# The even layer's output projection, taken out of its own stage and put between the heads of the prompt attention, into the preparation of the samples, and into the modulation

## Chip, cores, metric

One NeuronCore of a Trainium2 chip runs the whole kernel. The metric is the device time of one execution in microseconds. TensorE does the matmuls, VectorE, ScalarE and POOL (GpSimd) work elementwise, and SP (SyncE) issues most of the transfers between DRAM and on-chip memory.

## The reference

The program is one inference step of a decoder trunk of two layers, for a prompt of 1024 tokens and 8 sample tokens, with a model width of 1024, in f32. The part that matters here is the even layer and what follows it:

```python
xp, xs = x_prompt, x_sample
hp = modulate(xp, g_norm_mix[0], mp[0], mp[1])      # RMS norm, scale, shift
# even mixer: attention over the best 256 keys of each query, and a gated short convolution
o_a = dsa_core(q, qi, wi, t_pos, kidx, gather_kv, rel_bias, n_keep)
y_b, conv_state = short_conv(cg * xin, zero_buf, conv_w, conv_b)
out = jnp.concatenate([o_a, bg * y_b], axis=-1) @ w_out      # (1024, 1024) @ (1024, 1024)
xp = xp + mp[2] * op                                         # op, osm: out of prompt and samples
xs = xs + ms[2] * osm
xp = xp + mp[5] * moe_ffn(modulate(xp, g_norm_ffn[0], mp[3], mp[4]), ...)
```

`mp[2]` is one gate row of 1024 numbers for the whole prompt; each sample has a gate row of its own.

## The kernel before

The prompt is cut into eight tiles of 128 rows. `G["x"]` holds the residual stream on chip, eight prompt tiles and a ninth with the 8 sample rows. The program is a series of stages; each is a block in which every engine has a list of its own, and blocks are separated by barriers of all engines. Within a block, engines wait for each other by semaphores. The order of the work is written out by hand, as loops over tiles and steps.

The stages around the change are, in order: `stage_project` (input projection in six chunks of 438 columns, results written to the DRAM array `z_even`; SP's queue also carries other loads), `stage_even_prompt` (attention and convolution of the prompt), `stage_even_sample` (the same for the samples: a preparation with norms and transposes, then the logits over the cache, the key choice, the attention and the concatenation), `stage_residual_project` (output projection, times gate, plus x), and `stage_modulate` (norm, scale and shift of the sum, its transposes, the router's scores), called by `moe_sublayer`.

`stage_even_prompt` runs through periods p = 0 to 8 of 11 steps each. In period p the eight heads of tile p-1 are attended to; at the same time VectorE chooses the 256 best keys of each query of tile p, from tile 2 on, bit by bit (three rounds in each step, L1062 to L1065), and tile p+1 is prepared (norms, transposes, and from tile 2 on four index products, in steps 3, 5, 7 and 9). In step k, TensorE computes the logits of head k, transposes the probabilities of head k-1 and multiplies those of head k-2 with the values. The values of head k-2 wait until VectorE has scaled the output of head k-3 (`o_scaled`), since there is one bank `o_ps`. VectorE takes the logits of head k together with the bias that POOL made (`largest`, L1010), ScalarE takes their exponentials. Transposes of keys and queries, the index products and the transposes of the finished rows go through one bank, `side_ps`: TensorE waits for `side_read` before it fills it, ScalarE for `side_filled` before it empties it. POOL makes the biases of the heads (L976, L977) and, in between, the convolution in pieces (`conv`, L1217 to L1235). SP loads the next rows and the convolution's inputs.

## Time and profile before

| | us |
|---|---|
| median of 3 runs (lowest, highest) | 4928.4 (4923.9, 4934.8) |
| the profiled execution: time, span | 4923.7, 4921.9 |
| TensorE busy | 3652.9 (74% of the span) |
| VectorE, ScalarE, POOL busy | 1789.0, 885.8, 593.3 |
| prompt attention, from period 1 to its end | 506 to 1074.8 |
| stage of the output projection, even layer | 1293.3 to 1423.6 |
| modulation behind it | 1423.6 to 1476.8 |

The span is the time from the first to the last instruction of the core. Times of instructions count from its start. The profile tells for each engine when an instruction ran, and how long the engine sat idle before it and for whom.
### The profile page before, as it was taken

To read this page: it belongs to the slowest core of one execution; us is meant where nothing else is said; L and a number is where in the kernel's file an instruction comes from. 1 tells how busy PE (TensorE), PEld (TensorE's weight loads), DVE (VectorE), ACT (ScalarE), POOL (GpSimd) and SP (SyncE) were. 2 spreads that over 40 slices of the span, in tenths; PEclk is the share of its full clock that TensorE was granted. 3 is DMA by queue.
4 is the path that set the end of the run, shared out by engine and by line. 5 is a ranking of instruction groups with operands and counts; after the bars stand their busy time and mean duration, and the time that the engine had idled before them with its cause. 6 is when DMAs were issued, how large, how long until landed. Compare 5 with 4: busy or idle time off the path is not lost. (4 is left out here: it accounts for less than half of the span.)

```text
span 4921.9 us, 47118 instructions
## 1 busy us (share of the span) xinstructions
PE 3652.9 (74%) x15047; PEld 2147.6 (44%) x15048; DVE 1789.0 (36%) x3970; ACT 885.8 (18%) x1625; POOL 593.3 (12%) x813
## 2 busy tenths in 40 slices
PE   5997566754577999499969999154788657499995
PEld 2343333442233444244448887143566423244442
DVE  2000688854332111320046664424554321411113
ACT  1000322221010000110023332013444310100001
POOL 0000422232000000100021111022211110000001
PEclk8999555666788999799979988575788868799997
DMA  6662210002117964312120000141000031476463
GB/s 232 235 206 95 69 42 21 16 29 79 41 49 291 323 235 145 109 66 80 52 76 16 31 31 1 42 108 31 18 15 5 36 108 41 163 278 217 169 217 139
DMA packets 219220, 511.53 MB, mean 104 GB/s; under 512 B 30545, under 2 KB 87722, under 8 KB 212109
## 3 DMA queue, kind: packets, MB, share of 16 engines
q1 hardware_dynamic: 194752, 431.15, 25.5%
q0 software_dynamic: 16768, 52.57, 3.2%
q10 hardware_dynamic: 7504, 25.35, 1.3%
q8 instruction: 104, 1.70, 0.1%
q14 instruction: 92, 0.75, 0.1%
HBM read 440.26 MB, written 80.87 MB: 106 GB/s over the span
## 5 line engine op out<-in xcount | busy, mean ns | idle before, releaser
L785 PE MATMUL z_ps<-w_cols,featT 128*128 128x438 f32 (+1 forms) x1664 | 635.8, 539 | 3.6 <-PEq L114 3.6
L785 PEld LDWEIGHTS z_ps<-w_cols,featT 128*128 128x128 f32 x1664 | 313.3, 191 | 330.3 <-issue 330.3
L2356 PE MATMUL g_ps<-wg,xT 128*128 x736 | 327.5, 598 | 1.7 <-ACT xT L2385 0.8
L2373 PE MATMUL y_ps<-wd,hT 128*128 x736 | 326.8, 597 | 1.3
L2356 PE MATMUL u_ps<-wu,xT 128*128 x736 | 323.4, 592 | 0.0
L812 DVE COPY z_cols<-z_ps 128x438 f32<-128x438 f32 (+1 forms) x52 | 32.1, 617 | 658.0 <-PE z_ps L785 546.8
L2413 DVE TENSOR_TENSOR hid<-sg,u_ps 128x512 f32<-128x512 f32 x46 | 31.6, 686 | 608.1 <-PE u_ps L2356 608.1
L1025 ACT ACTIVATE lg<-lg,nmax 128x128 f32<-128x128 f32 (+7 forms) x192 | 143.7, 748 | 521.0 <-DVE nmax L1010 520.7
L993 PE MATMUL t_ps<-ident,lg 128*128 128x128 f32 x816 | 154.9, 324 | 106.8 <-ACT probT L1032 66.7
L877 PE MATMUL mix_ps<-w_out_cols,featT 128*128 128x512 f32 x512 | 222.6, 595 | 0.0
L2356 PEld LDWEIGHTS g_ps<-wg,xT 128*128 128x128 f32 x736 | 141.2, 192 | 180.0 <-issue 180.0
L2356 PEld LDWEIGHTS u_ps<-wu,xT 128*128 128x128 f32 x736 | 139.8, 190 | 176.0 <-issue 176.0
L2373 PEld LDWEIGHTS y_ps<-wd,hT 128*128 128x128 f32 x736 | 136.0, 190 | 164.9 <-issue 164.9
L1010 DVE CUSTOM_DVE_ANT_0 lg<-lg_ps,biased 128x128 f32<-128x128 f32 (+7 forms) x192 | 139.0, 724 | 183.9 <-PE lg_ps L984 168.0
L993 PEld LDWEIGHTS t_ps<-ident,lg 128*128 128x128 f32 x816 | 116.6, 168 | 182.1 <-ACT lg L1025 130.2
L1062 DVE TENSOR_SCALAR_CACHE_REDUCE top_flag<-top_signed,top_guess 128x384 f32<-128x384 f32 (+5 forms) x186 | 175.8, 945 | 5.6
L1001 PE MATMUL o_ps<-V,probT 128*128 128x64 f32 x576 | 109.4, 358 | 75.3 <-DVE cat L1435 75.2
L617 PE MATMUL hT_ps<-ident,h_tile 128*128 128x128 f32 (+1 forms) x288 | 54.3, 352 | 136.1 <-DVE h_tile L585 131.8
L877 PEld LDWEIGHTS mix_ps<-w_out_cols,featT 128*128 128x128 f32 x512 | 97.0, 191 | 127.4 <-issue 125.7
L828 ACT COPY z_cols<-z_ps 128x438 f32<-128x438 f32 (+1 forms) x52 | 27.4, 527 | 668.5 <-PE z_ps L785 668.5
L2421 DVE COPY y_rows<-y_ps 128x512 f32<-128x512 f32 x46 | 31.8, 692 | 310.6 <-PE y_ps L2373 310.6
L1001 PEld LDWEIGHTS o_ps<-V,probT 128*128 128x128 f32 x576 | 104.8, 273 | 83.8 <-issue 82.3
(737 smaller groups left out, 5640.9 us busy)
## 6 DMA issues: line engine op xcount, KB each, us to landing
wg<-in_w_expert_gate SPq DMA_DIRECT2D x32, 2048.0 KB, 8.3
wu<-in_w_expert_up SPq DMA_DIRECT2D x32, 2048.0 KB
wd<-in_w_expert_down SPq DMA_DIRECT2D x32, 2048.0 KB
w_ada_later<-in_w_ada SPq DMA_DIRECT2D x40, 1024.0 KB, 5.4
y_slots<-y_rows ACTq DMA_DIRECT2D x46, 512.0 KB, 8.0
cx<-z_even SPq DMA_DIRECT2D x24, 512.0 KB, 4.7
w_cols<-in_o_w_in SPq DMA_DIRECT2D x12, 886.0 KB, 7.0
z_odd<-z_cols SPq DMA_DIRECT2D x48, 221.5 KB
```

What stands on the lines that cost most here:

```text
L617: last = pe.transpose(hT_ps[t % RING][:, k, 0:rows], h[t % RING][0:rows, k * P:(k + 1) * P], G["ident"][0:rows, 0:rows])
L785: last = pe.matmul(acc[q % 4][:, 0:n], featT[:, k, m * P:(m + 1) * P], w[i % 2][:, k, 0:n], start=(k == 0), stop=(k == KC - 1))
L812: dve.tensor_copy(out[i % 2][:, m, 0:n], acc[q % 4][:, 0:n]).then_inc(copied_dve, 1)
L877: last = pe.matmul(acc[q % 4][:, :], featT[:, k, m * P:(m + 1) * P], w[half][:, k, :], start=(k == 0), stop=(k == KC - 1))
L993: last = pe.transpose(self.t_ps[:, j, :], self.lg[n % 2][:, j * P:(j + 1) * P], ident[:, :])
L1001: last = pe.matmul(self.o_ps[:, :], self.probT[n % 2][:, j, :], v, start=(j == 0), stop=(j == len(values) - 1))
L1010: dve.tensor_tensor_reduce(self.lg[n % 2][:, 0:width], self.lg_ps[n % 2][:, 0:width], self.biased[n % 2][:, P:P + width], -1.0, 3e38, ALU. ...
L1025: act.activation(self.lg[n % 2][:, 0:width], self.lg[n % 2][:, 0:width], ACT.Exp, bias=self.nmax[:, n % 2:n % 2 + 1], scale=-1.0, accum_ou ...
L1062: step(dve.tensor_scalar(self.flag[:, 0:n], self.sign[:, 0:n], now[:, :].bitcast(F32), 0.0, ALU.is_ge, ALU.add, accum_out=self.count[:, :] ...
L2356: last = pe.matmul(ps[:, :], xT[:, j, :], wt[:, ring, j, :].rearrange("p one f -> p (one f)"), start=(j == 0), stop=(j == KC - 1))
L2373: last = pe.matmul(y_ps[:, cols], hT[:, f, :], X.down[:, ring, f, cols] .rearrange("p one f -> p (one f)"), start=(f == 0), stop=(f == FC ...
L2421: dve.tensor_copy(y[:, 0:512], y_ps[:, 0:512]).then_inc(y_dve, 1)
```

## The change

`MixedRows` computes x + features @ (w_out * gate) for a tile of the prompt in quarters of 256 columns: eight matmuls of features and one of the identity with the rows of x, summed in the same bank. The weights lie in the place of the prompt's x: they are loaded over it near the end of `stage_project`, and POOL multiplies them with the gate in the first pass of its loop (period 1). The rows of x come from DRAM again, tile by tile, ScalarE copies the sum over them, and SP stores them to a new DRAM array `x_mid`. Tiles 0 to 6 are done in periods 2 to 8, the quarters in steps 1, 4, 6 and 8 (`BESIDE`), through the bank `side_ps`; tile 7 is done in the first block of `stage_even_sample`, with four banks of its own. While the samples' keys are chosen, SP loads all eight tiles back from `x_mid`. The stage of the output projection is gone in the even layer. The 8 sample rows are projected by `SampleOut` inside the modulation that follows: its loads go out on ScalarE's queue, and the ninth tile's squares, root and modulation come after its sums. The odd layer is as before.

```diff
+    TURNED = 2 if sample is not None else RING
+    GROUPS = ((0, 3), (3, 6), (6, 8), (8, 9)) if sample is not None else ((0, 3), (3, 6), (6, 9))
...
+                    if g == 3:
+                        act.wait_ge(sample.added, 2)
...
-                for t in range(6, NM):
-                    one(t)
+                if sample is None:
+                    for t in range(6, NM):
+                        one(t)
+                else:
+                    step = InOrder(dve)
+                    sample.S.prepare(dve, G, G["smp_feat"])
+                    sample.add(dve, step, 0)
+                    one(6)
+                    sample.add(dve, step, 1)
+                    root_inputs(3)
+                    one(7)
+                    inverse(3)
+                    one(8)
...
+                    if sample is not None and t in (4, 5):
+                        sample.fold(pe, t - 4)
+                    if sample is not None and t in (3, 4):
+                        sample.sum(pe, t - 3)
...
+                    if w_out is not None and i == NCH - 2:
+                        sp.dma_start(G["x"][:, 0:TILES, :], w_out.rearrange("(k p) n -> p k n", p=P)).then_inc(w_out_loaded, 16)
...
+class MixedRows:
+    WIDE = 256
+    PARTS = D // WIDE
+    def __init__(self, nc, c, G, source, tiles):
+        self.w = G["x"][:, 0:TILES, :]
+        self.ident, self.featT = G["ident"], G["featT"]
+        self.source, self.dst, self.tiles = source, G["x_mid"], tiles
+        self.rows = tile_of(nc, c, "mixed_rows", [P, D])
+        self.sems = signals(nc, c, "out_gate_loaded w_gated mixed_loaded mixed_ready mixed_stored")
+        self.gate_loaded, self.gated, self.loaded, self.ready, self.stored = self.sems
+    def load_gate(self, sp, G, layer):
+        sp.dma_start(self.rows[:, :], G["mod"][0, layer, 2 * D:3 * D].partition_broadcast(P)).then_inc(self.gate_loaded, 16)
+    def scale(self, pool, k):
+        if k == 0:
+            pool.wait_ge(self.gate_loaded, 16)
+        pool.tensor_tensor(self.w[:, k, :], self.w[:, k, :], self.rows[:, :], ALU.mult).then_inc(self.gated, 1)
+    def load(self, sp, i):
+        at = self.tiles[i] * P
+        if i:
+            sp.wait_ge(self.stored, 16 * i)
+        sp.dma_start(self.rows[:, :], self.source[at:at + P, :]).then_inc(self.loaded, 16)
+    def store(self, sp, i):
+        at = self.tiles[i] * P
+        sp.wait_ge(self.ready, self.PARTS * (i + 1))
+        sp.dma_start(self.dst[at:at + P, :], self.rows[:, :]).then_inc(self.stored, 16)
+    def sum(self, pe, ps, i, j):
+        if j == 0:
+            pe.wait_ge(self.loaded, 16 * (i + 1))
+        m, cols = self.tiles[i], slice(j * self.WIDE, (j + 1) * self.WIDE)
+        for k in range(KC):
+            pe.matmul(ps, self.featT[:, k, m * P:(m + 1) * P], self.w[:, k, cols], start=(k == 0), stop=False)
+        return pe.matmul(ps, self.ident[:, :], self.rows[:, cols], start=False, stop=True)
+    def take(self, act, ps, i, j):
+        act.copy(self.rows[:, j * self.WIDE:(j + 1) * self.WIDE], ps).then_inc(self.ready, 1)
+        act.wait_ge(self.ready, self.PARTS * i + j + 1)
+class SampleOut:
+    def __init__(self, nc, c, G, w_dram):
+        self.x = G["x"]
+        self.view = w_dram.rearrange("(k p) n -> p k n", p=P)
+        self.w = [tile_of(nc, c, f"w_out_cols{i}", [P, KC, 512]) for i in range(2)]
+        self.gate = tile_of(nc, c, "gate_rows", [NB, D])
+        self.gated = tile_of(nc, c, "gated_rows", [NB, 512])
+        self.S = SampleStrips(nc, c, sums=1, parts=1)
+        self.own = signals(nc, c, "out_loaded0 out_loaded1 out_gate_loaded s_gated s_added")
+        self.loaded, (self.gate_loaded, self.s_gated, self.added) = self.own[0:2], self.own[2:]
+        self.sems = self.own + self.S.sems
+    def load(self, act, G, layer):
+        act.dma_start(self.gate[:, :], G["mod"][1:1 + NB, layer, 2 * D:3 * D]).then_inc(self.gate_loaded, 16)
+        for half in range(2):
+            act.dma_start(self.w[half][:, :, :], self.view[:, :, half * 512:(half + 1) * 512]).then_inc(self.loaded[half], 16)
+    def sum(self, pe, half):
+        pe.wait_ge(self.loaded[half], 16)
+        self.S.sum_parts(pe, half, self.w[half], 512)
+    def fold(self, pe, half):
+        self.S.fold_parts(pe, half, 512, self.s_gated)
+    def add(self, dve, step, half):
+        cols = slice(half * 512, (half + 1) * 512)
+        if half == 0:
+            dve.wait_ge(self.gate_loaded, 16)
+        dve.wait_ge(self.S.summed, half + 1)
+        step(dve.tensor_tensor(self.gated[:, :], self.S.sum_ps[0][:, :], self.gate[:, cols], ALU.mult), self.s_gated)
+        step(dve.tensor_tensor(self.x[0:NB, TILES, cols], self.x[0:NB, TILES, cols], self.gated[:, :], ALU.add), self.added)
...
+        BESIDE = {1: 0, 4: 1, 6: 2, 8: 3}
...
+                    if t == 2:
+                        sp.wait_ge(X.gated, KC)
+                    if t >= 3:
+                        X.store(sp, t - 3)
+                    if t >= 2:
+                        X.load(sp, t - 2)
...
+                X.store(sp, TILES - 3)
+                X.load(sp, TILES - 2)
+                X.store(sp, TILES - 2)
+                sp.wait_ge(X.stored, 16 * (TILES - 1))
...
+                        if u == 0:
+                            X.scale(pool, h)
...
+                def mixed(i, j):
+                    filled()
+                    X.take(act, side[:, 0:X.WIDE], i, j)
+                    act.sem_inc(side_read, 1)
...
+                        if p >= 2 and k - 1 in BESIDE:
+                            mixed(p - 2, BESIDE[k - 1])
...
+                def mixed(i, j):
+                    if i == 0 and j == 0:
+                        pe.wait_ge(X.gated, KC)
+                    pe.wait_ge(cat_copied, 2 * i + 2)
+                    free_side()
+                    X.sum(pe, side[:, 0:X.WIDE], i, j).then_inc(side_filled, 1)
...
+                        if p >= 2 and k in BESIDE:
+                            mixed(p - 2, BESIDE[k])
...
+            X = MixedRows(nc, c2, G, G["x_prompt"][0], range(TILES - 1, TILES))
...
+                    for j in range(X.PARTS):
+                        act.wait_ge(x_summed, j + 1)
+                        X.take(act, x_ps[j][:, 0:X.WIDE], 0, j)
...
+                    for j in range(2):
+                        X.sum(pe, x_ps[j][:, 0:X.WIDE], 0, j).then_inc(x_summed, 1)
...
+                    for j in range(2, X.PARTS):
+                        X.sum(pe, x_ps[j][:, 0:X.WIDE], 0, j).then_inc(x_summed, 1)
...
+                    sp.dma_start(G["x"][:, 0:TILES, :], G["x_mid"].rearrange("(t p) d -> p t d", p=P)).then_inc(x_back, 16)
+                    sp.wait_ge(x_back, 16)
...
-            stage_residual_project(nc, G, 0, G["e_w_out"][0], 2)
-        moe_sublayer(nc, G, 0)
+        moe_sublayer(nc, G, 0, G["e_w_out"][0])
```

On TensorE, in period 2 of the prompt attention (heads of tile 1), these rows stand before the change. `lg_ps` are logits, `t_ps` the transposed probabilities, `o_ps` the outputs of a head, `side_ps` the shared bank.

```order
L993 MATMUL t_ps<-ident,lg_1921 128x128 x2
L1001 MATMUL o_ps<-V,probT_1926 128x64 x2
L1352 MATMUL side_ps<-KiT,qiT 128x512
L984 MATMUL lg_ps_1917<-KT,qTz_1897 128x256
L993 MATMUL t_ps<-ident,lg_1922 128x128 x2
L1001 MATMUL o_ps<-V,probT_1925 128x64 x2
L984 MATMUL lg_ps_1918<-KT,qTz_1897 128x256
```

After the change the same place reads:

```order
L1113 MATMUL t_ps<-ident,lg_1925 128x128 x2
L1121 MATMUL o_ps<-V,probT_1930 128x64 x2
L1495 MATMUL side_ps<-KiT,qiT 128x512
L1104 MATMUL lg_ps_1921<-KT,qTz_1901 128x256
L1113 MATMUL t_ps<-ident,lg_1926 128x128 x2
L1121 MATMUL o_ps<-V,probT_1929 128x64 x2
L983 MATMUL side_ps<-x,featT 128x256 x8
L984 MATMUL side_ps<-mixed_rows,ident 128x256
L1104 MATMUL lg_ps_1922<-KT,qTz_1901 128x256
```

The quarter (L983, L984) stands between the values of one head and the logits of the head after next.

On POOL, in period 1, between the biases (`biased`) and the pieces of the convolution (`cx`), before:

```order
L1221 TENSOR_TENSOR cx_1887<-cx_1887 128x512
L1222 TENSOR_TENSOR cx_1887<-cx_1887,cw 128x512
L977 TENSOR_TENSOR biased_1924<-causal_bank,near_bias 128x256
L1224 TENSOR_TENSOR cx_1886<-cx_1886,cw 128x512
L977 TENSOR_TENSOR biased_1923<-causal_bank,near_bias 128x256
```

and after the change:

```order
L1355 TENSOR_TENSOR cx_1891<-cx_1891 128x512
L1356 TENSOR_TENSOR cx_1891<-cx_1891,cw 128x512
L965 TENSOR_TENSOR x<-x,mixed_rows 128x1024
L1097 TENSOR_TENSOR biased_1928<-causal_bank,near_bias 128x256
L1358 TENSOR_TENSOR cx_1890<-cx_1890,cw 128x512
L965 TENSOR_TENSOR x<-x,mixed_rows 128x1024
L1097 TENSOR_TENSOR biased_1927<-causal_bank,near_bias 128x256
```

One product of weights and gate (L965) stands ahead of every bias from head 1 on.

On TensorE, in the modulation behind the even layer, the transposes of a tile (`hT_ps`) and the router's sums and folds (`r_part_ps`, `r_l_ps`) take turns before the change:

```order
L1994 MATMUL r_part_ps<-featT_ffn,w_router_sb 32x128 x8
L617 MATMUL hT_ps_10117<-ident,h_tile_10111 128x128 x8
L2008 MATMUL r_l_ps<-r_fold,r_part_sum 128x16
L1994 MATMUL r_part_ps<-featT_ffn,w_router_sb 32x128 x8
L617 MATMUL hT_ps_10118<-ident,h_tile_10112 128x128 x8
```

After the change the sample rows' sums (`smp_part_ps`) and folds (`smp_ps`) stand among them:

```order
L2162 MATMUL r_part_ps<-featT_ffn,w_router_sb 32x128 x8
L700 MATMUL smp_part_ps_10315<-w_out_cols_10307,smp_T 32x512 x8
L644 MATMUL hT_ps_10326<-ident,h_tile_10321 128x128 x8
L2176 MATMUL r_l_ps<-r_fold,r_part_sum 128x16
L2162 MATMUL r_part_ps<-featT_ffn,w_router_sb 32x128 x8
L717 MATMUL smp_ps_10316<-smp_part_10313,smp_fold 8x512
L700 MATMUL smp_part_ps_10315<-w_out_cols_10308,smp_T 32x512 x8
L644 MATMUL hT_ps_10327<-ident,h_tile_10322 128x128 x8
```

The first sum comes ahead of the transposes of tile 4, the second ahead of those of tile 5.

## Rows read from the trace of the kernel before

**Rows 1.** Busy us (instructions) of each engine by stretch; clock, DMA share, GB/s.

```profile
core 0: us, PE busy (x) PEld busy (x) DVE busy (x) ACT busy (x) POOL busy (x), PEclk, DMA share, GB/s
506.00:535.00 29.00, 16.61 (x49) 10.61 (x48) 13.09 (x40) 13.48 (x39) 19.82 (x20) 0.50 0.35 123
535.00:1026.50 491.50, 315.96 (x976) 197.87 (x976) 425.53 (x1109) 123.37 (x252) 124.36 (x118) 0.58 0.09 32
1026.50:1074.80 48.30, 37.12 (x224) 28.76 (x224) 12.91 (x32) 18.40 (x26) 20.25 (x20) 0.82 0.00 0
1074.80:1095.60 20.80, 0.96 (x10) 0.87 (x10) 11.74 (x17) 1.49 (x2) 12.38 (x14) 0.50 0.05 12
1180.00:1268.00 88.00, 4.79 (x10) 1.39 (x8) 66.48 (x147) 2.35 (x3) 0.00 (x0) 0.50 0.02 5
1293.30:1423.60 130.30, 118.73 (x292) 49.86 (x292) 25.75 (x41) 1.17 (x2) 0.32 (x1) 0.95 0.10 37
1423.60:1476.80 53.20, 22.36 (x234) 17.27 (x234) 25.12 (x26) 22.58 (x43) 1.33 (x7) 0.69 0.32 112
```

**Rows 2.** Timeline (start, us, engine, line, out<-in, idle before) of the output projection's start.

```profile
1301.64 3.64 PE L667 MATMUL smp_part_ps<-w_out_cols,smp_T 128*32 128x512 f32 x16 [9.27 <-DMA w_out_cols<-in_e_w_out]
```

**Rows 3.** Costliest group of that stage: busy us, mean ns, idle before.

```profile
L877 PE MATMUL mix_ps<-w_out_cols,featT 128*128 128x512 f32 x256 | 111.6, 597 | 0.0
```

**Rows 4.** Busy time by shorter stretches, columns as in rows 1.

```profile
1293.30:1306.60 13.30, 4.96 (x18) 1.43 (x19) 0.90 (x5) 0.59 (x1) 0.32 (x1) 0.50 0.91 331
1306.60:1421.00 114.40, 113.77 (x275) 48.43 (x273) 23.98 (x35) 0.59 (x1) 0.00 (x0) 1.00 0.01 3
...
1036.90:1067.60 30.70, 29.09 (x203) 23.80 (x201) 9.86 (x27) 13.85 (x19) 10.42 (x11) 1.00 0.00 1
```

**Rows 5.** Timeline of TensorE in period 8, two heads' logits.

```profile
1032.94 3.62 PE L984 MATMUL lg_ps<-KT,qTz 128*128 128x512 f32 x4
...
1043.63 1.94 PE L984 MATMUL lg_ps<-KT,qTz 128*128 128x512 f32 x4
```

**Rows 6.** Timeline of period 3, step 4 to the head of step 5.

```profile
633.73 1.38 PE L1001 MATMUL o_ps<-V,probT 128*128 128x64 f32 x6
...
634.91 1.59 PE L984 MATMUL lg_ps<-KT,qTz 128*128 128x384 f32 x2
...
639.65 0.56 DVE L1010 CUSTOM_DVE_ANT_0 lg<-lg_ps,biased 128x384 f32<-128x384 f32 x1
```

**Rows 7.** Timeline of period 6, the same place.

```profile
887.40 1.51 PE L984 MATMUL lg_ps<-KT,qTz 128*128 128x512 f32 x4
...
892.40 0.96 DVE L1010 CUSTOM_DVE_ANT_0 lg<-lg_ps,biased 128x768 f32<-128x768 f32 x1
```

**Rows 8.** Waits of VectorE in 535 to 1026.5: us in total, times, longest.

```profile
DVE lg L1010 <- PE lg_ps L984: 22.8, 10, 4.1
```

**Rows 9.** Timeline of period 1, POOL and VectorE.

```profile
518.64 1.26 POOL L1222 TENSOR_TENSOR cx<-cx,cw 128x512 f32<-128x512 f32 x1
...
529.85 0.73 POOL L977 TENSOR_TENSOR biased<-causal_bank,near_bias 128x256 f32<-128x256 f32 x1
...
531.55 0.29 DVE L1010 CUSTOM_DVE_ANT_0 lg<-lg_ps,biased 128x128 f32<-128x128 f32 x1
```

**Rows 10.** Timeline of TensorE between step 9 of period 3 and step 1 of 4.

```profile
662.93 1.51 PE L1001 MATMUL o_ps<-V,probT 128*128 128x64 f32 x6 [3.66 <-DVE cat L1435]
...
679.90 1.11 PE L993 MATMUL t_ps<-ident,lg 128*128 128x128 f32 x4 [2.43 <-ACT lg L1025]
```

**Rows 11.** DMA issues: count, KB each, median us from issue to landing.

```profile
cx<-z_even SPq DMA_DIRECT2D x21, 512.0 KB, 4.6
...
y_slots<-y_rows ACTq DMA_DIRECT2D x46, 512.0 KB, 8.0
```

**Rows 12.** Timeline of the samples' preparation, TensorE's first instructions.

```profile
1091.90 0.70 PE L1836 MATMUL s_prep_ps<-ident,s_qn 8*128 8x8 f32 x5 [20.74 <-DVE s_qn L1865]
```

**Rows 13.** Timeline of the modulation, VectorE's first instructions.

```profile
1429.98 2.35 DVE L589 SCALAR_TENSOR_TENSOR amp_b<-amp_b,gain_b 128x1024 f32<-128x1024 f32 x2 [8.08 <-DMA amp_b<-mod]
```

94 lines of the change are left out of this document (60 added, 34 removed).

## The prediction

> **What bounds the kernel now.** I read the busy time by stretch first, since no engine's share of the whole says what one stage waits for. The prompt attention of the even layer runs through nine periods; period p computes the heads of tile p-1 while VectorE picks the keys of tile p and the queries of tile p+1 are prepared. In periods 2 to 7 (535.00 to 1026.50) VectorE is busy 425.5 of 491.5 us and TensorE 316.0, at a mean granted clock of 0.58 [rows 1]: VectorE sets the pace, TensorE has time to spare. Two periods differ. In period 1 (506 to 535) neither is busy half of the time, and POOL, 19.8 of 29 us, is. In period 8 (from 1026.50) VectorE has nothing to pick, and TensorE is busy 37.1 of 48.3 us. The output projection that the change takes apart is a stage of its own, 1293.3 to 1423.6, with TensorE busy for 118.7 of 130.3 us and nothing beside it but a few products on VectorE: its whole length [rows 1] is on the path, between barriers. Its first sums wait 9.27 us for weights [rows 2], and its 128 matmuls take 111.6 us, 0.87 us each [rows 3], at the full clock, which the stretch from 1306.6 shows as 1.00; the stretch before that, in which the sums had begun at 1301.64, shows 0.50 [rows 2, 4].
>
> **What goes.** The stage itself: 130.3 us, from its first load to the next stage's start [rows 1]. The sum of the prompt rows, eight tiles in four quarters each, comes back elsewhere (seven tiles behind the heads, the eighth in the preparation of the samples); so does the sample rows' part.
>
> **Attention: the size of a quarter.** Nine matmuls of 256 columns, eight of features and one with the identity that adds x. From 0.87 us for 512 columns a quarter is 9 x 0.435 = 3.9 us at the full clock and 7.8 us at half. The level in the rows beside it is visible: two 512-column matmuls take 1.94 us in the warm part of period 8 and 3.62 us in its cold part [rows 5]. No row shows a quarter, so 3.9 and 7.8 are its bounds, and I take the middle, 5.9 us, since periods 2 to 7 lie between the two levels.
>
> **Periods 2 to 7.** In period 3, VectorE needs head 5's logits at 639.65; TensorE starts the values of the head before at 633.73, and the next logits at 634.91, 1.59 us long [rows 6]. The quarter of step 4 goes between these two. Then the logits are there at 634.9 + 5.9 + 1.2 = 642.0 (logits in the middle too), 2.4 us late; at half clock 634.9 + 7.8 + 1.6 = 644.3, 4.7 us late; at the full clock 634.9 + 3.9 + 0.8 = 639.6, on time. In period 6 the logits begin at 887.40 (1.51 us at the higher level) and VectorE wants the next at 892.40 [rows 7]: 887.4 + 5.9 + 2.3 = 895.6, 3.2 late; bounds 0.4 and 5.8. VectorE is the path, so such a wait counts in full, and behind it on VectorE stand the rounds of the key choice. So 2.5 us for the quarters of steps 4 and 6, two in each of six periods: 30 us. The quarter of step 1 falls into TensorE's longest idle time (VectorE then squares and normalises the next tile): nothing; the next key transposes now wait for ScalarE to empty the shared bank, behind the exponentials of step 2, which they met anyway. The quarter of step 8 delays no logits, but the last index product and so the last score: 1 us each, 6 us (cold: 4). Against this stands what a busier TensorE gives back: in these periods VectorE already waits 22.8 us in 10 waits for logits that come behind index products at the low clock [rows 8]; half of that, 11 us. Sum 25 us; bounds: all at half clock 12 x 5.3 + 6 x 4 = 88, all at the full one 12 x 0.2 - 11 = -9.
>
> **Period 1.** The eight products of gate and weights, 128 x 1024 on POOL, stand behind the pieces of the convolution. One of 512 columns takes 1.26 us there, and the biases of head 7 begin at 529.85 just ahead of its logits' turn on VectorE at 531.55: POOL is the chain of this period [rows 9]. Twice the columns, 2.5 us; seven stand ahead of head 7's bias, 17.5 us, less the 1 us between its end and 531.55: 17 us. Behind POOL waits VectorE. A lower bound is 8 us, if the products overlap with waits that I don't see; the upper is 20, all eight.
>
> **Period 8.** From 1036.9 TensorE is busy 29.1 of 30.7 us at clock 1.00 [rows 4] and is the path: four quarters at 3.9, and half clock for part of the first, 16 us (bounds 12 and 31). The rows' loads and stores: between the copy of a tile's last quarter (step 9) and the next tile's first (step 1) lie some 18 us (in period 3 the values of step 9 begin at 662.93, the turn of step 1 in period 4 ends at 681.0 [rows 10]); a load of 512 KB takes 4.6 us in this stretch, and a store of that size 8.0 us elsewhere [rows 11]. Together 12.6 us: hidden, but the last store adds about 2 us at the end. Attention: 25 + 17 + 16 + 2 = 60 us.
>
> **Preparation of the samples** (1074.8 to 1095.6). TensorE is idle for 20.74 us until it transposes at 1091.90 [rows 12]; two quarters hide there, 16 us at worst. The other two come behind the transposes: 2 x 3.9 to 7.8, taken as 11, then ScalarE's copy and a store before the stage may end, 5; the row load ahead of the small ones costs about nothing: 16 us (12 to 24).
>
> **Loads of 4 MB.** The weights come in beside the last chunk of the input projection, and x comes back beside the sample's key choice, where DMA moves 5 GB/s for 88 us [rows 1]; when the same weights came in before, DMA moved 331 GB/s [rows 4], by which 4.2 MB are 13 us. Both cost nothing; without the cover it would be these 13 us each.
>
> **Modulation with the sample rows** (53.2 us now). Two sums of eight matmuls, 3.64 us each at the low clock [rows 2, 4], stand in a chain of TensorE, ScalarE and VectorE tile by tile: 7.3. VectorE now holds tiles 6 and 7 back behind two folds that must come round through ScalarE, and tile 8 behind squares made after them: about 3 us for each, 9. Amplitudes are ready at 1429.98 now [rows 13]; 4 MB of weights start beside them on ScalarE's queue: 3 us. Sum with small issues: 20 us (14 to 30). The Trainium skill, "DMA: Bandwidth & Descriptors", section "Queues, rings and completion order", says that the engines take turns between the queues that have work; by that the amplitudes' 1 MB would wait for about as many bytes of weights, some 3 us at the 331 GB/s of [rows 4], and not for all 4.2 MB, 13 us. No run here has shown the two queues together.
>
> **The sum.** -130.3 + 60 + 16 + 20 = -34 us. The profiled execution took 4923.7 us (span 4921.9); the three runs have a median of 4928.4, 4.7 more, with which I compare: 4894.
>
> **Rivals.** *TensorE warms fully.* With a quarter in every other step TensorE has nearly no idle time, and the clock stays at 1.00 as it does from 1036.9 [rows 4]: periods 2 to 7 give -9, period 1 17, period 8 14, the last store 2, preparation 13 and modulation 17. -130.3 + 54 = -76: 4852. For it speaks period 8, against it the mean of 0.58 in periods 2 to 7, with TensorE busy for 64% of them [rows 1]. The Trainium skill, "TensorE: Matmul & The Clock Gate", Part 1, says that being throttled is the default and that activity releases it; that is this rival's rule, and by it alone the sum would be its 4852.
> *It stays cold.* The clock doesn't rise within a quarter since the waits for VectorE and the shared bank break the work up: 88 in periods 2 to 7, 17, 22, 2, and 20 + 24 behind: 173, so +43: 4971, slower. It decides at 59 us more in periods 2 to 7 instead of 25 (130.3 less the 71 of the other terms): from there on nothing is won. For it speaks the clock of 0.50 in period 1, with TensorE busy 16.6 of 29 us, against it 0.82 in period 8 [rows 1].
> *The row traffic is late.* If the next tile's rows come 5 us after step 1 in each of seven periods, since the store waits on SP behind the convolution's loads, 35 us are added: 4929, no change. Against it stand the 18 us of room.
>
> **Chances.** Forecast 0.60, warm 0.17, cold 0.13, late rows 0.10. 0.2% of the time, 10 us, is about what a measurement here can tell from no change. Faster takes the warm rival and all of the forecast but 0.04, with 0.01 of the late rows: 0.74. Within: 0.04 and 0.07, 0.11. Slower: cold and 0.02: 0.15. The range runs from the warm case, 4850, towards the cold one as far as the bounds of attention (+35), preparation and modulation allow together: 4850 to 4945. The forecast's own is 4868 to 4922.
>
> **What would show it.** After: no stage between the samples and the modulation; period 1 some 46 us; periods 2 to 7 together 515, with VectorE's wait for logits at 35 to 60 us and TensorE's clock at 0.7 or more; period 8 64; the preparation 37; the modulation 73. I am wrong if the clock in periods 2 to 7 stays under 0.65, or if POOL's products run beside waits in period 1.

## The result and the profile after

The changed kernel takes 4848.2 us, the median of four runs (4839.29 to 4852.69), against 4926.2 for the kernel before on the same chip (4923.94 to 4934.82). The ratio is 0.984 with a 95% interval of 0.9827 to 0.9853: 78 us faster. The forecast was 4894 in a range of 4850 to 4945, so the direction was right, and the time lies 46 us under the forecast and 2 us outside its range. It is close to the 4852 of the rival "TensorE warms fully". The profiled execution took 4850.5 us with a span of 4848.9.

Busy time by stretch of the changed kernel, columns as in [rows 1]. The stretches are period 1, periods 2 to 7, period 8, the samples' preparation, and the modulation with the next stage's first 2 us:

```profile
506.00:552.10 46.10, 18.19 (x52) 11.30 (x52) 17.28 (x42) 13.17 (x39) 37.68 (x28) 0.50 0.24 83
552.10:1036.70 484.60, 362.64 (x1408) 259.56 (x1408) 425.04 (x1106) 132.72 (x276) 124.85 (x119) 0.75 0.13 46
1036.70:1099.50 62.80, 51.24 (x296) 42.05 (x296) 12.93 (x33) 19.88 (x30) 20.22 (x20) 0.93 0.02 9
1099.50:1133.40 33.90, 18.87 (x82) 15.66 (x82) 11.77 (x17) 2.98 (x6) 12.41 (x14) 0.80 0.12 39
1330.99:1398.00 67.01, 30.29 (x270) 20.18 (x270) 28.70 (x37) 23.74 (x46) 1.58 (x8) 0.65 0.44 152
```

Beside [rows 1]: period 1 is 17 us longer, with POOL busy for 37.7 of its 46.1 us. Periods 2 to 7 are 7 us *shorter*, though TensorE is busy 47 us more in them; VectorE does the same 425 us of work, and the granted clock has gone from 0.58 to 0.75. Period 8 is 14.5 longer, the preparation 13.1.

From here on I use sharper marks, which every run has: the barrier before the attention, VectorE's first selection instruction (539.33 before, 555.73 after; what lies between is "periods 0 and 1"), the last mask (1026.5 and 1036.7), and the barriers behind. By these, the change in us: start of the attention +1.0, periods 0 and 1 +15.4, periods 2 to 7 -6.2, period 8 +14.1, preparation +13.1, the sample's other stages +0.2, the stage that went -129.4, modulation +12.8. That is -79.0, and the barrier behind the modulation stands at 1396.0 where it stood at 1475.0. The spans differ by 73.0, so 6 us come back in the later stages of this pair of executions. No code of the change is there, and 6 us is within what these stages vary by: from the start of the modulation's last router fold to the end of the span it is 3449.0 and 3448.2 us in two executions of the kernel before, 3455.0 and 3451.4 in two of the changed one, and 3445.4 to 3455.0 in all twelve executions of kernels that leave nothing out.

VectorE's waits in periods 2 to 7 of the changed kernel (us in total, times, longest), for [rows 8]:

```profile
DVE lg L1130 <- PE lg_ps L1104: 20.6, 14, 4.1
DVE score L1593 <- ACT rel L1421: 7.4, 7, 2.3
```

The sum for the logits has hardly moved (22.8 before), and by it one would say that nothing happened. Sorted by head, two opposite things did. In the kernel before all ten waits stand at head 0 (4.1 us, once) and at heads 4 and 6, whose logits come behind index products: 10.8 and 8.6 us over the periods (each sum for head 4 includes one wait of 0.7 us that the profile puts down to transposes and so counts in a row of its own). In the changed kernel heads 4 and 6 wait 4.0 and 1.5, and heads 5 and 7, behind the quarters of steps 4 and 6, which never waited, wait 6.9 and 4.9 us in nine waits. The wait for scores fell from 11.4 to 7.4. Together -13.9 + 11.8 - 4.0 = -6.1 us, where the stretch changed by -6.2.

One wait of each kind. First the changed kernel at the place of [rows 6] (period 3, step 4 and head 5), TensorE and then VectorE, timeline with start, us, and in brackets the idle time before and its releaser:

```profile
654.49 5.08 PE L983 MATMUL side_ps<-x,featT 128*128 128x256 f32 x16
...
659.84 0.81 PE L1104 MATMUL lg_ps<-KT,qTz 128*128 128x384 f32 x2
```

```profile
660.78 0.56 DVE L1130 CUSTOM_DVE_ANT_0 lg<-lg_ps,biased 128x384 f32<-128x384 f32 x1 [1.53 <-PE lg_ps L1104]
```

The quarter takes 5.4 us from its start to that of the logits (5.9 forecast), and then the logits take 0.81 us where they took 1.59: the quarter itself has brought TensorE to its higher level. Head 5 waits 1.53 us (2.4 forecast).

Now head 4 of period 6. Before, TensorE and VectorE:

```profile
879.53 2.07 PE L1352 MATMUL side_ps<-KiT,qiT 64*128 64x512 f32 x2 [0.73 <-ACTq L1287]
881.53 2.93 PE L984 MATMUL lg_ps<-KT,qTz 128*128 128x512 f32 x4
```

```profile
884.59 0.96 DVE L1010 CUSTOM_DVE_ANT_0 lg<-lg_ps,biased 128x768 f32<-128x768 f32 x1 [3.83 <-PE lg_ps L984]
```

The same head after the change, index products and logits, and VectorE:

```profile
896.52 1.12 PE L1495 MATMUL side_ps<-KiT,qiT 64*128 64x512 f32 x2 [0.73 <-ACTq L1423]
897.58 1.56 PE L1104 MATMUL lg_ps<-KT,qTz 128*128 128x512 f32 x4
```

```profile
899.81 0.96 DVE L1130 CUSTOM_DVE_ANT_0 lg<-lg_ps,biased 128x768 f32<-128x768 f32 x1
```

Index products and logits of the same size take half as long, and VectorE has no wait in front of head 4 at all. The granted clock, from the first index product to the logits' end, was 0.50 before and 1.00 after. By groups (busy us, mean ns, idle before) over periods 2 to 7, before and then after:

```profile
L1001 PE MATMUL o_ps<-V,probT 128*128 128x64 f32 x432 | 89.5, 382 | 73.2 <-DVE cat L1435 73.1
L984 PE MATMUL lg_ps<-KT,qTz 128*128 128x512 f32 x72 | 63.0, 985 | 1.9 <-PE side_ps L1341 1.2 <-PE side_ps L1377 0.3
L1352 PE MATMUL side_ps<-KiT,qiT 64*128 64x512 f32 x48 | 47.8, 1096 | 2.9 <-ACTq L1287 2.9
```

```profile
L983 PE MATMUL side_ps<-x,featT 128*128 128x256 f32 x384 | 113.8, 462 | 0.0
L1121 PE MATMUL o_ps<-V,probT 128*128 128x64 f32 x432 | 68.5, 316 | 13.9 <-DVE cat L1587 13.7
L1104 PE MATMUL lg_ps<-KT,qTz 128*128 128x512 f32 x72 | 50.7, 805 | 2.0 <-PE side_ps L1484 1.2 <-PE side_ps L1520 0.3
L1495 PE MATMUL side_ps<-KiT,qiT 64*128 64x512 f32 x48 | 29.1, 688 | 10.8 <-ACTq L1435 7.8 <-ACTq L1423 2.9
```

The quarters' feature products cost 113.8 us of TensorE, and the three other groups alone do the same work in 52 us less.

### The profile page after: what moved, and what is told of

It is laid out like the page before. It is cut to its first block and busy times, and to the rows that moved or that the text cites. A ratio compares the mean times of both kernels' runs of the same rounds, so it can differ in the third digit from the quotient of the medians.

```text
span 4848.9 us, 47822 instructions
## 1 busy us (share of the span) xinstructions
PE 3625.0 (75%) x15367; PEld 2193.7 (45%) x15368; DVE 1770.4 (37%) x3940; ACT 897.4 (19%) x1658; POOL 611.5 (13%) x821
## 5 line engine op out<-in xcount | busy, mean ns | idle before, releaser
L1113 PE MATMUL t_ps<-ident,lg 128*128 128x128 f32 x816 | 146.7, 312 | 90.4 <-ACT probT L1152 46.1
L983 PE MATMUL side_ps<-x,featT 128*128 128x256 f32 x448 | 130.0, 455 | 0.0
L2211 POOL DMA_INDIRECT xb<-h_rows,slot_ids x44 | 42.4, 963 | 650.6 <-PE xT_ps L2512 650.6
L1121 PE MATMUL o_ps<-Vw,probT 128*128 128x64 f32 x480 | 77.7, 313 | 58.4 <-DVE nsa_o L4084 58.4
L1152 ACT COPY probT<-t_ps 128x128 f32<-128x128 f32 (+7 forms) x192 | 114.4, 596 | 16.2 <-PE t_ps L1113 12.3
```

The source lines that it names most:

```text
L983: pe.matmul(ps, self.featT[:, k, m * P:(m + 1) * P], self.w[:, k, cols], start=(k == 0), stop=False)
L1113: last = pe.transpose(self.t_ps[:, j, :], self.lg[n % 2][:, j * P:(j + 1) * P], ident[:, :])
L1121: last = pe.matmul(self.o_ps[:, :], self.probT[n % 2][:, j, :], v, start=(j == 0), stop=(j == len(values) - 1))
L1152: act.copy(self.probT[n % 2][:, 0:blocks, :], self.t_ps[:, 0:blocks, :]).then_inc(self.pT_copied, 1)
L2211: pool.indirect_dma_start(out=self.xb[s][:, :], out_offset=None, in_=G["h_rows"], in_offset=bass.IndirectOffsetOnAxis(ap=at, axis=0)).then ...
```

## The experiments

Theory 1: the quarters raise the granted clock, and what they take from the path in periods 2 to 7 comes back through TensorE's other work. Its rivals: they fit into idle time and the clock has no part (theory 2); or they cost their length, and something else in the change gave the time back (theory 3). Twelve runs followed, ten of further kernels and one more of each of the two. In two kernels part of the computation is left out; the later stages depend on the data and took some 40 us longer there, so that their total (in brackets) is no measure and only the stages up to the modulation are compared. "p0-1", "p2-7", "p8" are the stretches by the marks above.

| kernel | p0-1 | p2-7 | clock in p2-7 | p8 | preparation | median us |
|---|---|---|---|---|---|---|
| before / again | 53.6 / 53.8 | 487.2 / 488.8 | 0.58 / 0.62 | 45.7 / 44.3 | 21.8 / 21.9 | 4926 |
| before, idle products | 53.7 | 478.6 | 0.75 | 63.0 | 21.7 | 4933.2 |
| before, twice as many | 53.6 | 545.4 | 0.83 | 73.9 | 22.9 | 5017.1 |
| after / again | 69.0 / 68.9 | 481.0 / 481.2 | 0.76 / 0.76 | 59.8 / 64.6 | 34.9 / 33.5 | 4848.2 / 4849.6 |
| thin quarters | 68.5 | 483.2 | 0.63 | 48.4 | 27.8 | (4873.8) |
| no tails | 68.8 | 485.1 | 0.75 | 59.1 | 25.4 | (4870.0) |
| scale early | 66.0 | 478.8 | 0.76 | 59.8 | 34.0 | 4842.6 |
| scale on VectorE | 55.1 | 486.2 | 0.75 | 58.9 | 36.7 | 4838.8 |
| scale on VectorE, and idle work at the start | 64.7 | 483.7 | 0.76 | 62.4 | 35.8 | 4844.9 |
| scale on VectorE, and halves | 55.0 | 533.1 | 0.70 | 59.0 | 33.9 | 4873.7 |
| scale on VectorE, and odd steps | 55.2 | 560.9 | 0.71 | 59.1 | 35.8 | 4908.2 |
| scale on VectorE, and early preparation | 55.4 | 485.1 | 0.75 | 58.9 | 24.7 | 4819.8 |

**Idle products in the kernel before.**

```
+   FILL = (1, 4, 6, 8)
+   def filler(i, j):                          # TensorE
+       pe.wait_ge(cat_copied, 2 * i + 2)
+       free_side()
+       x, cols = G["x"], slice(j * 256, (j + 1) * 256)
+       for k in range(KC):
+           pe.matmul(side[:, 0:256], featT[:, k, i * P:(i + 1) * P], x[:, k, cols], start=(k == 0), stop=False)
+       pe.matmul(side[:, 0:256], ident[:, :], x[:, 0, cols], start=False, stop=True).then_inc(side_filled, 1)
...
+                       if p >= 2 and k - 1 in FILL:      # ScalarE, a step later
+                           filled()
+                           act.sem_inc(side_read, 1)
```

> The kernel before, with idle work added: at the places of the quarters (steps 1, 4, 6 and 8 of periods 2 to 8) TensorE does nine products of 256 columns into the side bank whose result nobody reads; ScalarE only hands the bank back. Nothing else of the change is there, and the output is that of the kernel before. Theory 1 (clock): although 28 quarters of work are added, periods 2 to 7 get shorter than the 491.5 us of before, 478 to 488 us, at a granted clock of 0.8 or more, and period 8 gets 10 to 15 us longer, so that the whole is within 0.2% of before. Theory 2 (idle time alone): periods 2 to 7 stay at 491 to 493 us. Theory 3 (length on the path): they take 515 to 525 us, and the whole is 0.6 to 0.9% slower.

Periods 2 to 7 take 478.6 us; heads 4 and 6 wait 7.0 us instead of 19.4, heads 5 and 7 12.0 instead of none, the scores 3.1 instead of 11.4. The stretch and VectorE's waits in it:

```profile
539.96:1018.60 478.64, 362.15 (x1403) 256.32 (x1401) 423.99 (x1103) 123.10 (x251) 124.15 (x118) 0.75 0.09 30
```

```profile
DVE lg L1010 <- PE lg_ps L984: 22.4, 14, 4.1
DVE score L1456 <- ACT rel L1287: 3.1, 4, 1.0
```

Adding work that does nothing made the stretch 8.5 us shorter than in one execution of the kernel before and 10.2 shorter than in the other. Nothing else of the change was there, so what gave the time back is what the products do to TensorE. Theory 1 stands, 2 and 3 fall. (The expectation's stretch began at 535 as in [rows 1]; by that mark the 478.6 are about 483, inside the 478 to 488 of theory 1.) Two figures of theory 1 missed: the clock was 0.75 and not 0.8 or more, and period 8, where TensorE is the path, got 17.3 us longer and not 10 to 15, which took more than the gain back in this execution. As a whole the kernel has a ratio of 1.0006 (0.9994 to 1.0019).

**Thin quarters.** `X.sum` keeps only its last line, the product with the identity.

> The changed kernel with the eight feature products of every quarter left out, so that a quarter is its one product with the identity (the projection of the prompt rows is not computed). Waits, evictions, loads and stores stay. Theory 1 (the quarters keep TensorE's clock at its high level, and what they take in periods 2 to 7 is given back by all other TensorE work there): without them the granted clock of periods 2 to 7 falls back towards the 0.6 to 0.7 of before, and periods 2 to 7 get no shorter than the 484.6 us of the changed kernel, rather longer, 485 to 500 us; period 8 loses only the quarters themselves, some 14 us. Theory 2 (the quarters lie in TensorE's idle time and the clock has no part in it): 484.6 us or a little less. Theory 3 (they cost TensorE's path their length, as forecast, and something else gave the time back): periods 2 to 7 take 455 to 470 us.

Periods 2 to 7 take 483.2 us at 0.63, 2 us longer than with the full quarters, within the spread of that code (478.8 to 486.2 us in seven executions of kernels whose instructions there are the same). So the eight feature products have a net price near zero there, as theory 1 has it. (From the mark of the expectation it is about 487, inside its 485 to 500.) The gap from 487 to 483 already comes with the identity products alone, at a mean clock of 0.63, hardly above the 0.62 of the kernel before in its second execution. The mean does not explain that, but the places do. Head 4's waits fell from 10.8 to 2.7 us, head 6's rose from 8.6 to 10.4, and the scores' rose from 11.4 to 13.6: together -4.1, with the stretch 4.0 shorter. The table has VectorE's wait in us, and the granted clock from the first index product to the end of the head's logits. (In period 2 no wait there is over 0.7 us, and period 7 has no index products.)

| period, head | before | after | thin quarters | before, idle products |
|---|---|---|---|---|
| 3, head 4 | 1.21 at 0.50 | none at 0.78 | 1.20 at 0.50 | 1.20 at 0.50 |
| 3, head 6 | 1.21 at 0.50 | 0.36 at 0.70 | 1.31 at 0.50 | none at 1.00 |
| 4, head 4 | 2.08 at 0.50 | 0.26 at 0.65 | none at 0.76 | 2.08 at 0.50 |
| 4, head 6 | 2.08 at 0.50 | none at 1.00 | 2.00 at 0.50 | none at 1.00 |
| 5, head 4 | 2.95 at 0.50 | 3.01 at 0.50 | 0.76 at 0.78 | 1.04 at 0.57 |
| 5, head 6 | 2.13 at 0.50 | none at 1.00 | 2.69 at 0.50 | 0.11 at 0.79 |
| 6, head 4 | 3.83 at 0.50 | none at 1.00 | none at 1.00 | 1.97 at 0.55 |
| 6, head 6 | 2.87 at 0.50 | 1.12 at 0.80 | 3.83 at 0.50 | none at 1.00 |

Wherever the clock was 0.50, the wait was 1.2 to 3.8 us in whichever kernel, as long as in the kernel before at the same place or somewhat longer; wherever it was 1.00, there was none. This ties the time given back to the clock at these places, and it shows why a mean over the stretch misleads.

Period 8, where TensorE is the path, is 11.4 us shorter than in the changed kernel's first execution and 16.2 shorter than in its second; the changed kernel's feature products are busy for 16.3 us there. So there the same products cost most or all of their length.

**Twice the idle work**, in the kernel before: `for k in range(2 * KC + 1)` in place of `range(KC)`.

> The kernel before with twice the idle work: 18 products of 256 columns at each of the places in which the single dose had 9 (which brought periods 2 to 7 from 487.2 to 478.6 us and the granted clock there from 0.58 to 0.75). Nobody reads their result. If the gain is the clock's and its price is the length of what is put in, the clock rises little more (0.85 to 0.95) and the second dose of 24 x 3.9 = 94 us of TensorE's time no longer fits: periods 2 to 7 take 490 to 530 us. If TensorE had room for any of it, they stay below 479 us.

```profile
539.63:1085.00 545.37, 443.14 (x1835) 330.80 (x1833) 424.04 (x1103) 123.11 (x251) 124.35 (x118) 0.83 0.08 26
```

545.4 us, 66.7 more than with the single dose, for a clock of 0.83 in place of 0.75, and 15 us beyond the upper end expected. The first dose pays for itself; the second adds 81 us to TensorE's busy time (443.1 against 362.2) and costs 0.8 us for each of them.

**Where the quarters stand.** Two versions on top of the one with the products on VectorE (below). Halves: `WIDE = 512`, `BESIDE = {4: 0, 8: 1}`.

> The kernel with VectorE's products, and the attention's quarters of 256 columns merged into halves of 512, at steps 4 and 8 only: half as many visits to the side bank and half as many products with the identity, the same columns, each visit twice as long. If a quarter costs nothing in periods 2 to 7 because it fits into TensorE's idle time behind a head (487 less 313 us in before, 3.6 us for each of 48 heads, against 3.9 us for a quarter at full clock), a half of 7.8 us doesn't fit, and periods 2 to 7 get 8 to 25 us longer than with quarters. If only the clock counts and the place does not, they stay within 4 us of the quarters' 481 us.

Odd steps: `BESIDE = {3: 0, 5: 1, 7: 2, 9: 3}`, behind the step's index products.

> The kernel with VectorE's products, and the same quarters of 256 columns at steps 3, 5, 7 and 9 of a period, right behind the index products of these steps, in place of 1, 4, 6 and 8. The same work and nearly the same warmth, at other places. If what a quarter costs is decided by whether it fits in one gap between two heads (index products of two parts are 1.4 us beside 3.9 us for a quarter), periods 2 to 7 get 15 to 60 us longer than with the quarters apart from the index products (481 to 486 us). If only the sum of TensorE's work and its clock count, they stay within 5 us.

Both went beyond the upper ends that I had named: 533.1 and 560.9 us against 486.2. The waits of VectorE, halves first:

```profile
DVE lg L1130 <- PE lg_ps L1104: 48.7, 16, 5.7
DVE score L1591 <- ACT rel L1419: 16.5, 7, 3.7
DVE cat L1585 <- PE o_ps L1121: 15.3, 6, 3.9
```

```profile
DVE lg L1130 <- PE lg_ps L1104: 91.9, 17, 9.7
DVE cat L1585 <- PE o_ps L1121: 14.4, 5, 3.4
```

With halves, head 5 waits 29.1 us over the six periods, and head 4, whose logits run at 0.50 in all six again, waits 10.4, nearly its 10.8 of before. With odd steps, heads 4 and 6 wait 42.5 and 41.3. Period 3 of the odd steps shows one:

```profile
646.38 2.07 PE L1493 MATMUL side_ps<-KiT,qiT 64*128 64x512 f32 x2
...
649.19 0.79 PE L1493 MATMUL side_ps<-KiT,qiT 64*128 64x128 f32 x2 [0.73 <-ACTq L1421]
...
650.44 6.49 PE L983 MATMUL side_ps<-x,featT 128*128 128x256 f32 x16 [0.46 <-issue]
```

```profile
658.14 0.56 DVE L1130 CUSTOM_DVE_ANT_0 lg<-lg_ps,biased 128x384 f32<-128x384 f32 x1 [7.65 <-PE lg_ps L1104]
```

The gap between two heads' logits is full with the index products and ScalarE's turn on the shared bank; the quarter behind them goes to VectorE's wait in full. So both hold: the clock gives, and a piece costs nothing only where it fits between two heads.

**POOL's products ahead of time.**

```
+               for k in range(KC):
+                   X.scale(pool, k)
                for u in range(TILES):
                    pool.wait_ge(mask_made, u + 1)
...
-                        if u == 0:
-                            X.scale(pool, h)
```

> The changed kernel with POOL's eight products of the matrix with the gate done in one row ahead of its first wait for a mask, where it is idle from 487 to 513 us waiting for the convolution's rows, in place of one behind each head of period 1. If period 1 is longer by 16.4 us because POOL is what VectorE waits for there, period 1 goes back to about its length of before, and the kernel is 13 to 17 us faster than the changed one, 4832 to 4835 us. Rival: the longer period 1 hid something else (the loads of the first rows that are mixed, the first tile's transposes), or the products now delay the first bias rows of period 1 (8 x 2.34 = 18.7 us in 26 us of idle time): then 3 us or less is won.

Only 3.0 us came back in periods 0 and 1, and the kernel takes 4842.6 us where I expected 4832 to 4835. That is the size the rival named, but for neither of its reasons. POOL's products indeed ran from 488.3 to 507.7, where POOL is free, but VectorE prepares tile 0 then. VectorE, in this kernel and in the changed one, between the same two instructions:

```profile
494.53 1.34 DVE L1560 TENSOR_SCALAR rms<-rms 128x10 f32<-128x10 f32 x1
495.90 2.26 DVE L1561 TENSOR_SCALAR wi<-zt 128x4 f32<-128x4 f32 x1
498.20 0.22 DVE L1565 RECIPROCAL rms<-rms 128x10 f32<-128x10 f32 x1
498.45 4.75 DVE L1572 TENSOR_TENSOR qn<-zt,rms 128x256 f32<-128x256 f32 x2
```

```profile
492.57 0.17 DVE L1560 TENSOR_SCALAR rms<-rms 128x10 f32<-128x10 f32 x1
492.77 0.17 DVE L1561 TENSOR_SCALAR wi<-zt 128x4 f32<-128x4 f32 x1
493.09 0.22 DVE L1565 RECIPROCAL rms<-rms 128x10 f32<-128x10 f32 x1
493.34 0.89 DVE L1572 TENSOR_TENSOR qn<-zt,rms 128x256 f32<-128x256 f32 x2
```

A scaling of four columns takes 2.26 us in place of 0.17, and the square and the two last products of this preparation take 2.31 us each, close to the 2.34 us of one product of POOL. So it looks as if each such instruction of VectorE waits inside itself for the end of one of POOL's. The Trainium skill, "SBUF — State Buffer", section "Who interferes with whom", says that the two engines share one pair of ports as an exclusive lock held for a whole instruction, which VectorE's instructions with two SBUF inputs and some copies and scalings need; this trace agrees: the products with two inputs and the scalings grew, the reciprocal (0.22 us) and the reduction (0.82 us) did not. That VectorE waits for the boundary of a product is read from the durations: no row of waits shows it, since no semaphore is in it.

**The products on VectorE.**

```
+                for k in range(3):
+                    X.scale(dve, k)
                squares(0)
                normalise(0)
+                for k in range(3, KC):
+                    X.scale(dve, k)
```

> The changed kernel with the eight products of the matrix with the gate done by VectorE in place of POOL: three ahead of its first work on tile 0 and five behind tile 0's normalisation, both places where it stood idle (486.3 to 490.9 and 494.9 to 499.8 us in the changed kernel). The run with POOL's products moved ahead had shown that they lengthen VectorE's own instructions while they run (a normalisation product 2.27 us in place of 0.43) and cost period 0 some 12 us. If the 16.4 us of period 1 are POOL's time alone, and VectorE's products (an estimate of 1.2 us each, from the 0.82 us of its product of 640 columns) lie in its waits, period 1 ends within 3 us of before's 539.3 us and the kernel takes 4830 to 4836 us. Rival: VectorE's products push tile 0 and the first heads by their 9 to 10 us: 4840 us or more.

```profile
487.80 3.50 DVE L965 TENSOR_TENSOR x<-x,mixed_rows 128x1024 f32<-128x1024 f32 x3 [1.39 <-DMA mixed_rows<-mod]
...
495.27 6.41 DVE L965 TENSOR_TENSOR x<-x,mixed_rows 128x1024 f32<-128x1024 f32 x5
501.60 0.81 DVE L1556 TENSOR_TENSOR sq<-zt 128x640 f32<-128x640 f32 x1
```

Periods 0 and 1 take 55.1 us, 1.5 more than in the kernel before; 13.9 of the 15.4 us are back. Eight products are 9.9 us on VectorE where POOL needed 18.8, and they push nothing but the next tile's squares by 1.8 us. The time is 4838.8 (ratio 0.9826, 0.9811 to 0.9842), 3 us above the upper end that I expected; in the profiled execution periods 2 to 7 took 486.2 us, 5 more than in the changed kernel.

**Idle work in periods 0 and 1**, nine products at each of six places on top of that.

> The kernel with VectorE's products, plus idle work of TensorE ahead of tile 0's transposes, behind its queries', and at four steps of period 1 (each 9 products of 256 columns that nobody reads). Period 1 runs at a granted clock of 0.50 to its end in every kernel so far. If a raised clock shortens the chain of the short heads there (TensorE's part of a head is some 2 of 3.6 us), periods 1 and 2 together get 3 to 8 us shorter. If the idle products stand in the chain's way before they raise the clock (6.5 us each at half clock), period 1 gets 5 to 20 us longer.

Against the version with the products on VectorE, periods 0 and 1 became 9.6 us longer, at a clock of 0.79 instead of 0.50: the second prediction. Where the heads are short, idle products stand in the chain and the clock they buy does not pay.

**No tails.** The preparation without the last tile's projection, the modulation with `sample=None`.

> The changed kernel without the projection of the last prompt tile inside the sample's preparation (its rows are loaded and stored as they are) and without the sample rows' projection inside the modulation (that part is not computed). It prices both stages: if their growth is all due to the work put into them, preparation goes from 33.9 back to 21 to 24 us and the modulation back to 53 us, some 25 us in all, and the attention and all the rest stay as they are. Rival: part of the growth is the stages' new loads and the wider store (wait on loads in the preparation, two transposition banks in place of three in the modulation): then 5 us or more of the preparation's 13 stays.

```profile
1099.70:1125.10 25.40, 0.96 (x10) 0.87 (x10) 11.74 (x17) 1.49 (x2) 12.39 (x14) 0.50 0.16 51
1323.20:1373.40 50.20, 21.43 (x234) 16.67 (x234) 25.11 (x26) 22.57 (x43) 1.34 (x7) 0.70 0.34 119
```

The modulation takes 50.2 us, 2.5 less than before's 52.7, so all of its growth is the sample's projection. The preparation stays 3.6 above before's 21.8: the rows' load and the store are 3.6 us, the projection 9.5.

**Early preparation.** All 32 feature products at the stage's start; only the four with the identity wait for the rows, which are loaded last and stored first.

```
-                    for j in range(2):
-                        X.sum(pe, x_ps[j][:, 0:X.WIDE], 0, j).then_inc(x_summed, 1)
+                    m = TILES - 1
+                    for j in range(X.PARTS):
+                        for k in range(KC):
+                            pe.matmul(x_ps[j][:, 0:X.WIDE], X.featT[:, k, m * P:(m + 1) * P], ...)
+                    pe.wait_ge(X.loaded, 16)
+                    for j in range(X.PARTS):
+                        pe.matmul(..., X.ident[:, :], ...).then_inc(x_summed, 1)
                     pe.wait_ge(kn_ready, 1)
```

> The kernel with VectorE's products, and in the sample's preparation all 32 products with features of the last tile done at the stage's start, where TensorE otherwise stands idle for 7 us for the tile's rows and then again ahead of the transposes; the rows are loaded behind the convolution's weights, only the four products with the identity wait for them, and the finished tile is stored ahead of the last norm's results. Work and result are the same. If the 13 to 15 us by which the preparation had grown are TensorE's order, the late rows and the store at its end, it goes from 36.7 back to 22 to 25 us, and the kernel takes 4825 to 4829 us. Rival: the four quarters (an estimate of 6 + 3 x 4 = 18 us, from the first and the later quarters of this stage) end behind the last norm at 19.8 us and the transposes wait, or ScalarE's takes and the store push the end: 28 us or more.

```profile
1088.43 16.01 PE L2000 MATMUL mixed_ps<-x,featT 128*128 128x256 f32 x64 [4.04 <-PEq L114]
1104.29 1.89 PE L2004 MATMUL mixed_ps<-mixed_rows,ident 128*128 128x256 f32 x8
```

The 34.9 us of the changed kernel's preparation (36.7 in the version that this one builds on) become 24.7, inside the 22 to 25 expected. This is the fastest version: 4819.8 us (expected 4825 to 4829), ratio 0.9784 (0.9770 to 0.9798), against 4849.6 and 0.9842 (0.9827 to 0.9856) for the changed kernel on the same chip.

**Both kernels once more.**

> The changed kernel once more, as it is, for its time on the same chip as the versions beside it and for a second look at its stages. Periods 2 to 7 took 481.0, 478.8 and 485.1 us in three kernels whose instructions there are the same, so that this is their spread from run to run; another value from 478 to 487 us is expected, and a time of 4840 to 4853 us.

> The kernel before once more, as it is: how far do its own periods 2 to 7 (487.2 us at a granted clock of 0.58) differ between two executions? If as those of the changed kernel do, 484 to 490 us are expected. Below 482 us the gain seen in periods 2 to 7 would be a matter of the run, and the finding would shrink to this: the quarters cost nothing there.

Again 481.2 and 488.8 us. The kernel before moved by 1.7 us while its clock moved from 0.58 to 0.62; in all kernels with the changed kernel's code in that stretch it is 478.8 to 486.2. So the gain in periods 2 to 7 is 1 to 10 us, 5 between the means (of two executions and of seven). Of the kernel before there are only these two, but each of the seven is shorter than both. The mean clock of a stretch alone does not set its time: in the second execution of the kernel before the higher mean came without a change at heads 4 and 6, which in periods 2 to 6 ran at 0.50 as before and waited the same 19.4 us. Period 8 varies more in the changed kernel's code, 58.9 to 64.6 us.

## The prediction, step by step

- **The stage that goes**, -130.3: it went, -129.4 by the barriers.
- **A quarter**, 5.9 us on average: 128.1 us for 24 in periods 2 to 7, 5.3 us each. In period 8 (16.3 + 2.4) / 4 = 4.7.
- **Periods 2 to 7**, +25: this is the term that failed; -6 was measured. Of its parts, 2.5 us for each quarter of steps 4 and 6, 30 in all, were 11.8 (nine waits, 1.3 us on average, three of the twelve without a wait). What the prediction put as "logits in the middle too" was wrong: behind a quarter they run at the higher level, at 1.00 in all twelve places. The 6 us for step 8 did not appear; the waits for scores fell by 4.0, and the index products, on which they hang, are faster (688 instead of 1096 ns in the mean). The 11 us given back were 13.9, and only from heads 4 and 6; head 0's 4.1 us stayed. The prediction looked for the wait for logits at 35 to 60 us and found 20.6; its clock of 0.7 or more was 0.76. Neither of its two signs of being wrong appeared: the clock was not under 0.65, and POOL's products did not lie beside waits in period 1. The error lay where it had set no sign, in what the raised clock does to the waits.
- **Period 1**, +17: +15.4 to +17, at 2.34 us for a product (2.5 forecast). The chain was POOL's as told (TensorE's share was misread: 16.6 of 29 us is more than half, which changes nothing). What the prediction missed is that POOL also lengthens VectorE's own instructions, which is why moving the products earlier on POOL gave 3 us and moving them to VectorE 14.

VectorE's wait for the biases from 506 us to the end of period 1, before and after, then POOL and VectorE in period 1 of the changed kernel:

```profile
DVE lg L1010 <- POOL biased L977: 5.0, 1, 5.0
DVE lg L1130 <- POOL biased L1097: 24.7, 6, 7.3
```

```profile
519.49 2.40 POOL L965 TENSOR_TENSOR x<-x,mixed_rows 128x1024 f32<-128x1024 f32 x1
```

```profile
518.82 3.35 DVE L1572 TENSOR_TENSOR qn<-zt,rms 128x256 f32<-128x256 f32 x2
```

- **Period 8**, 16 and 2 for the last store: 14.1 in this pair of executions and 20.3 in the second one (64.6 against 44.3), so the 18 forecast lie between the two.
- **Preparation**, +16: +13.1. The two quarters in front hid as told. The rows' load ahead of the small ones, priced at nothing, made VectorE start 2.6 us later, 8.1 us after the stage's first load in place of 5.5. What came behind the transposes was shorter than the 11 us forecast, two quarters in 8.0 us, because it ran at the higher level. The eight feature products of the last quarter:

```profile
1123.80 3.62 PE L983 MATMUL mixed_ps<-x,featT 128*128 128x256 f32 x16
```

- **Loads of 4 MB**, 0: the sample's other stages took 0.2 us more, and the attention began 1.0 us later.
- **Modulation**, +20: +12.8, all of it the sample's projection (no tails). VectorE's wait for the first fold is long, but its tiles had run ahead by then:

```profile
1338.11 2.35 DVE L605 SCALAR_TENSOR_TENSOR amp_b<-amp_b,gain_b 128x1024 f32<-128x1024 f32 x2 [7.83 <-DMA amp_b<-mod]
...
1342.42 1.28 DVE L598 SCALAR_TENSOR_TENSOR h_tile<-x,h_ss,amp_b 128x1024 f32<-128x1024 f32 x1 [1.43 <-DMA shift_b<-mod]
...
1372.33 0.68 DVE L1023 TENSOR_TENSOR gated_rows<-smp_ps,gate_rows 8x512 f32<-8x512 f32 x1 [12.59 <-PE smp_ps L717]
```

The amplitudes' product began 7.1 us into the stage, 0.7 later than in [rows 13], and the shift cost a wait of 1.4: 2.1 us for the two queues together. The Trainium skill, "DMA: Bandwidth & Descriptors", section "Queues, rings and completion order", has the engines take turns between queues with work; the trace agrees in kind, with 2.1 us where that rule had given some 3.
- **The sum.** Forecast -34, measured -79 at the end of the modulation. 31 of the 45 us lie in periods 2 to 7, 7 in the modulation, 4 in period 8 with its store, 3 in the preparation.
- **The rivals.** Late row traffic did not happen: in periods 2 to 7 TensorE had no idle time (0.0 us) in front of the quarters' feature products. "It stays cold" did not either: the mean clock rose from 0.58 to 0.76 in place of staying. "TensorE warms fully" gave the time but not the picture: it had put a clock of 1.00 and quarters that cost 0.2 us each; the clock was 0.76, the quarters cost 1.0, and more came back than the rival had counted. So its nearness to the time is in part luck: its -9 for these periods was -6.2, and its 17 for the modulation 12.8. The Trainium skill, "TensorE: Matmul & The Clock Gate", Part 1, has throttling as the default that activity releases; this case's rows agree in direction (0.58 to 0.75 with the idle products alone), and the release lasts only over part of each period. I gave that side 0.17, because I read the clock of before as a property of the stretch, though it was one of the little work in it.

**What stays open.** How much a raised clock alone would win in periods 2 to 7, without the length of what raises it, no run shows: whatever raised it here also occupied TensorE. And why the changed kernel's period 8 took 59.8 us in one execution and 64.6 in another, with a clock of 0.94 and 0.87, is not explained.

## What to carry to other kernels

Work put on TensorE where another engine sets the pace is priced twice: its length counts only where it does not fit between two results that the pacing engine waits for, and against it stands what a raised clock takes off the waits that hang on TensorE. Look for those waits by place and not as a sum, since here 13.9 us fell and 11.8 rose under a sum that hardly moved. Keep pieces small and away from the steps that already carry extra work: the same columns in pieces of twice the size cost 47 us more, and the same pieces in the steps with index products 75. And ask of every engine's free time who else works then: POOL's was free, but not beside VectorE.
